# Unread matmuls placed in TensorE's waits during the first quarter of an eight-core backbone step

### Which function is being tuned?

```python
for i in range(DEPTH):
    mp = adaln(c_ctx[None, :], mod_w[i], mod_b[i])[:, :, None, :]
    ms = adaln(c, mod_w[i], mod_b[i])[:, :, None, :]
    hp = rmsnorm(xp, norm_mix[i]) * (1.0 + mp[:, 1]) + mp[:, 0]
    hs = rmsnorm(xs, norm_mix[i]) * (1.0 + ms[:, 1]) + ms[:, 0]
    op, os_ = ...    # i = 0: RG-LRU mixer (scan), i = 1: chunk MLP mixer
    xp = xp + mp[:, 2] * op
    xs = xs + ms[:, 2] * os_
    hp = rmsnorm(xp, norm_ffn[i]) * (1.0 + mp[:, 4]) + mp[:, 3]
    hs = rmsnorm(xs, norm_ffn[i]) * (1.0 + ms[:, 4]) + ms[:, 3]
    xp = xp + mp[:, 5] * swiglu(hp, ffn_w_gate[i], ffn_w_up[i], ffn_w_down[i])
    xs = xs + ms[:, 5] * swiglu(hs, ffn_w_gate[i], ffn_w_up[i], ffn_w_down[i])
```

### What was edited?

Two kinds of matmuls are added whose results are not read. First, behind each of the eight first conditioning pieces (`PRE`) a fixed number of 128x512 matmuls with the piece's own weights go into bank 6. Behind the last piece they also wait for the transposes of `mod_final`. Second, after the plan is made, `warm` goes through TensorE's planned waits of over 0.8 us that end before 400 us. At the start of each it puts up to ten 256-column matmuls into a bank that the plan has free; if the wait ends on ScalarE or VectorE, it adds further ones, each batch behind a planned task of that engine. To know when a bank is free, a task now keeps what it writes (`outs`) and what held those places before (`held`). What the kernel computes is unchanged.

```diff
...
+WARM = 400.0
+PRE = (5, 6, 9, 9, 4, 4, 4, 6)
...
+        t.held = []
         for r in wr:
             if r.w is not None:
-                deps.add(r.w)
-            deps.update(r.r)
+                t.held.append(r.w)
+            t.held.extend(r.r)
+        deps.update(t.held)
...
+    def warm(self, order, fn, banks, until):
+        done = {e: [t for t in order if t.eng == e and t.dsem is None] for e in ("act", "dve")}
+        pes = [t for t in order if t.eng == "pe"]
+        pos = {t: i for i, t in enumerate(pes)}
+        out, free = [], 0.0
+
+        def idle(i, at):
+            for t in pes[i:i + 40]:
+                bank = [banks[o] for o in t.outs if o in banks]
+                c = t.calls[0]
+                if len(bank) == 1 and c[0] == "matmul" and c[2].get("start") and all(x.finish <= at for x in t.held):
+                    return bank[0], list(t.held)
+            return None, None
+
+        def add(seq, at, k, bank, deps):
+            n = Task()
+            n.eng, n.seq, n.prio, n.dur, n.func, n.nbytes, n.dsem = "pe", seq, 9, k * 0.11, None, 0, None
+            n.slack, n.outs, n.held, n.users, n.ndep = 0.0, [], [], [], 0
+            rec = RecEng()
+            for _ in range(k):
+                n.last = fn(rec, bank)
+            n.calls = rec.calls
+            n.deps = deps
+            n.start, n.finish = at, at + n.dur
+            out.append(n)
+
+        for r in order:
+            if r.eng == "pe":
+                gap = r.start - free
+                if gap > 0.8 and r.start < until and free > 14.0 and r.deps:
+                    bank, held = idle(pos[r], free)
+                    k = int(min(0.45 * gap, 1.2) / 0.11)
+                    if bank is not None and k > 0:
+                        add(r.seq, free, k, bank, held)
+                        at = free + 1.8
+                        d = max(r.deps, key=lambda t: t.finish)
+                        for t in done.get(d.eng, ()) if d.dsem is None else ():
+                            if t.finish >= at and t.finish < r.start - 0.8 and t.start < r.start and t is not d:
+                                k = int(min(0.8, 0.6 * (r.start - 0.3 - t.finish)) / 0.11)
+                                if k > 0:
+                                    add(r.seq, t.finish + 0.2, k, bank, held + [t])
+                                at = t.finish + 1.6
+                free = r.finish
+            out.append(r)
+        return out
+
...
+        if l == 0 and G == 0 and PRE and kc < 7:
+            P.group([(lambda e: e.matmul(banks[6], lhsT=wv[:, 0:128], rhs=wv[:, 512:1024], start=True, stop=True))
+                     for _ in range(PRE[kc])], rd=[wres], wr=[BANK[6]], prio=0)
         if l == 0 and G == 1 and kc == 0:
             P.lastmm = P.tasks[-1]
         if kc == last:
             mod_final(l, G, part)
+            if l == 0 and G == 0 and PRE:
+                tr = [t for t in P.tasks[-12:] if t.eng == "pe" and t.calls[0][0] == "transpose"]
+                P.group([(lambda e: e.matmul(banks[6], lhsT=wv[:, 0:128], rhs=wv[:, 512:1024], start=True, stop=True))
+                         for _ in range(PRE[7])], rd=[wres], wr=[BANK[6]], extra=tr, prio=0)
...
         order = P.schedule()
+        if WARM:
+            order = P.warm(order, lambda e, b: e.matmul(b[:, 0:256], lhsT=A["onesB"][:], rhs=A["condT"][:].rearrange("p a b -> p (a b)"),
+                                                        start=True, stop=True), P.banks, WARM)
...
```

More of the change, by code:

```diff
@@ L129 @@
     __slots__ = ("eng", "seq", "prio", "dur", "fin_lat", "func", "nbytes", "calls", "last", "deps", "users",
-                 "ndep", "ready", "slack", "start", "finish", "dsem", "tok", "know")
+                 "ndep", "ready", "slack", "outs", "held", "start", "finish", "dsem", "tok", "know")
 SETS = {"exp": ("exp", "tanh"), "gelu": ("gelu", "tanh"), "sqrt": ("sqrt",), "lnexp": ("ln", "exp")}
@@ L162, in _add @@
         t.slack = slack
+        t.outs = list(wr)
         t.eng, t.seq = eng, len(self.tasks)
@@ L340, in emit_program @@
     BANK = [Res() for _ in range(8)]
+    P.banks = {BANK[i]: banks[i] for i in range(8)}
     RSTD = [Res(), Res()]
```

### What does the profiler show before the change?

The page is one execution under the profiler, slowest core; times in us unless marked ns, Lnnn a source line. Parts: engine busy times, 40 slices in busy tenths (PEclk is TensorE's granted clock), DMA queues, the critical chain, the costliest instruction groups (busy, mean ns, idle before and its releaser), DMA issues.

```text
span 1551.7 us, 19180 instructions; the slowest of 8 cores (1532.4 to 1551.7 us)
## 1 busy us (share of the span) xinstructions
PE 1419.1 (91%) x6479; PEld 633.6 (41%) x6608; DVE 906.2 (58%) x1316; ACT 650.8 (42%) x866; POOL 225.2 (15%) x377
## 2 busy tenths in 40 slices
PE   2856998679999999999999999999999999999997
PEld 0312333234444344444444444444444444344444
DVE  1577567265868846537873364628856437744446
ACT  2596788357888625442113132632025013301023
POOL 6011003115431210011101100011110001111000
PEclk9968787789999999999999999999999999999999
DMA  9988157759653692554635664342342535984402
GB/s 177 172 162 133 34 94 175 112 84 146 101 82 59 111 215 44 86 82 82 111 61 86 112 108 80 71 76 48 54 73 34 91 61 85 188 149 84 72 1 109
DMA packets 48643, 151.51 MB, mean 98 GB/s; under 512 B 5410, under 2 KB 8994, under 8 KB 48036
## 3 DMA queue, kind: packets, MB, share of 16 engines
q0 software_dynamic: 43776, 133.32, 52.2%
q1 hardware_dynamic: 4772, 16.96, 3.5%
HBM read 270.94 MB, written 8.42 MB: 180 GB/s over the span
## 4 chain that ended last, share of the span: by engine, by line
PE 80%; DMA 7%; issue 4%; ACT 4%; DVE 4%; POOL 0%; DVEq 0%; ACTq 0%; POOLq 0%
PE pb L110 80%; DMA ringF<-modw 3%; DMA ringF<-ffn_u 2%; ACT h L105 1%; DMA ringF<-ffn_d 1%; ACT reg L105 1%; ACT L105 1%; DMA x_fm<-xin 1%; DVE tmpn L112 1%; DVE x_fm L112 1%; DVE FS L116 1%; DMA tff<-lru_w_out 0%; ACT FS L105 0%; DMA ringM<-lru_in 0%; DMA ringM<-lru_w_out 0%
## 5 line engine op out<-in xcount | busy, mean ns | idle before, releaser
L110 PE MATMUL pb<-h,ringF 128*128 128x512 bf16 x2566 | 592.7, 385 | 18.3 <-ACT h L105 9.4
L110 PEld LDWEIGHTS pb<-h,ringF 128*128 128x128 bf16 x2624 | 257.8, 99 | 333.3 <-issue 48.0
L112 DVE SCALAR_TENSOR_TENSOR x_fm<-pb,modT,x_fm 128x512 f32<-128x512 f32 (+1 forms) x264 | 192.7, 733 | 194.2 <-PE pb L110 189.3
L110 PE MATMUL pb<-FS,ringF 128*128 128x512 bf16 x1282 | 295.5, 385 | 7.0 <-DMA ringF<-ffn_d 2.8
L105 ACT ACTIVATE tff<-pb 128x512 f32<-128x512 f32 x176 | 104.8, 595 | 392.7 <-PE pb L110 392.4
L112 DVE SCALAR_TENSOR_TENSOR tff<-tff,pb 128x512 f32<-128x512 f32 x176 | 120.3, 684 | 168.7 <-ACT tff L105 168.7
L110 PEld LDWEIGHTS pb<-FS,ringF 128*128 128x128 bf16 x1312 | 128.9, 99 | 164.2 <-issue 23.6
L116 DVE TENSOR_TENSOR FS<-tff,pb 128x512 bf16<-128x512 f32 x176 | 120.4, 685 | 72.8 <-PE pb L110 70.2
L105 ACT ACTIVATE h<-x_fm 128x1024 bf16<-128x1024 f32 (+2 forms) x86 | 84.1, 994 | 141.7 <-DVE x_fm L112 134.0
L105 ACT ACT_TABLE_LOAD x84 | 107.8, 1283 | 81.2 <-PE pb L110 73.8
L110 PE MATMUL pb<-h,ringM 128*128 128x512 bf16 x538 | 125.6, 385 | 7.7 <-DMA ringM<-lru_in 3.9
(11 more groups left out here) (142 smaller groups left out, 1175.8 us busy)
## 6 DMA issues: line engine op xcount, KB each, us to landing
ringF<-ffn_g POOLq DMA_DIRECT2D x45, 512.0 KB, 5.8
ringF<-ffn_u POOLq DMA_DIRECT2D x45, 512.0 KB, 7.0
ringF<-modw POOLq DMA_DIRECT2D x36, 512.0 KB, 8.3
ringF<-ffn_d POOLq DMA_DIRECT2D x36, 512.0 KB, 7.0
x_fm<-xin SPq DMA_DIRECT2D x4, 2048.0 KB, 12.2
yout<-x_fm SPq DMA_DIRECT2D x12, 512.0 KB, 10.2
ringM<-lru_in POOLq DMA_DIRECT2D x20, 256.0 KB, 5.4
ringM<-lru_w_out POOLq DMA_DIRECT2D x19, 256.0 KB, 4.9
```

Of the source, the lines that this page charges most:

```text
L110: "matmul": lambda e, a, k: e.matmul(*a, **k),
L112: "scalar_tensor_tensor": lambda e, a, k: e.scalar_tensor_tensor(*a, **k),
```

### What were the times without the change?

| what | before |
|---|---|
| span of the slowest core (of all cores) | 1551.7 us (1532.4 to 1551.7) |
| TensorE matmuls busy (PE) | 1419.1 us, 91%, 6479 instructions |
| VectorE busy (DVE) | 906.2 us, 58% |
| ScalarE busy (ACT) | 650.8 us, 42% |
| ScalarE's table loads | 107.8 us, 84 of them |
| granted clock, 40 slices (tenths) | 9968787789999999999999999999999999999999 |
| PE busy, 40 slices (tenths) | 2856998679999999999999999999999999999997 |
| chain that ended last | PE 80%, DMA 7%, issue 4%, ACT 4%, DVE 4% |

### What happened to the run time?

Run time stayed within half a per cent, down by 0.39%.

The kernel after took 1536.61 us, the median of 7 runs, and the kernel before 1543.08 us, also of 7. The ratio is 0.9961 with a 95% interval of 0.9949 to 0.9973: 0.4% faster.

The account below looks back on a forecast made before the run. In the first 400 us TensorE is held by its inputs, with half clock after waits; warming gains 8 to 9 us at most, less 2 to 3 us taken back, leaving 6 us: 1537 us, range 1527 to 1547.

Parts of the forecast that it names:

- The first conditioning: Extra matmuls beside the first conditioning pieces: about 0.5 us off the transposes and 1.3 us off six matmuls, 2 us.
- The waits up to 160 us: TensorE's waits up to 160 us, filled: 0.6 us behind one ScalarE wait, some 4 us for the others together.
- the wait near 84 us: Behind ScalarE's wait, the two matmuls at 84.65 us start at a higher clock: 0.6 us off.
- The long wait near 300 us: Behind ScalarE's wait, about 2 us off the first ten matmuls from 317.67 us.
- The wait that ends on a DMA: Wait of up to 8.5 us for `ringF`: only a 1.2 us burst added, half clock from 279.93 us stays.
- Two to three us given back by bursts that stand in the way: Bursts placed by planned time delay real work by up to 1.2 us each where waits are shorter: 2 to 3 us.
- ten misplaced bursts of 1.2 us: If the plan's waits are not the chip's, ten such bursts outweigh the gain: 1548 us; slower by over 0.3% 0.17.

### Why the time came out as predicted, and which terms were wrong

The prediction said 1537 us, a gain of 6 us, and the kernel took 1536.61 us, a gain of 6.5 us (ratio 0.9961, interval 0.9949 to 0.9973). The main cause is that TensorE starts the work behind two of its waits at a higher clock: with the added matmuls of the first conditioning alone the median of the cores whose clock held was 1.65 us shorter, and with those of the long waits behind 270 us added it was another 3.30 us shorter, 4.95 us of the 6.60 us of the whole change. The terms of the prediction were right or wrong as follows.

**The first conditioning, predicted 2 us: right, if a little high (measured 1.65 us, 0.90 to 2.65).** The granted clock from 42 to 44 us was 0.50 before and 1.00 after. Core 1 of the kernel before, timeline:

```profile
38.74 1.09 PE L118 MATMUL pb<-identF,tff 128*128 128x128 f32 x4 [1.34 <-DVE tff L113]
41.87 5.05 PE L110 MATMUL pb<-h,x_fm 128*128 128x512 bf16 x16 [2.04 <-DVE h L115]
...
53.67 0.81 PE L110 MATMUL pb<-reg,x_fm 128*128 128x512 bf16 x3
```

The kernel after, core 6:

```profile
39.12 0.63 PE L118 MATMUL pb<-identF,tff 128*128 128x128 f32 x4 [0.41 <-DVE tff L113]
...
41.97 4.10 PE L110 MATMUL pb<-h,x_fm 128*128 128x512 bf16 x16 [0.38 <-DVE h L115]
...
52.82 0.81 PE L110 MATMUL pb<-reg,x_fm 128*128 128x512 bf16 x3
```

The transposes give 0.46 us, the first sixteen matmuls 0.95 us; from the transposes to the three-matmul group it is 14.93 us before and 13.70 us after. On other cores of the kernel before that stretch was up to 16.4 us, and after it was 13.7 us on all eight.

**The waits up to 160 us, predicted 0.6 us behind the wait near 84 us and 4 us for the rest: the step that failed.** The clock did rise as forecast. The kernel before, core 1, and then the kernel after, core 6 (window, length, then busy time of PE, PEld, DVE, ACT and POOL, the granted clock, DMA share, GB/s):

```profile
78.00:100.00 22.00, 12.20 (x40) 3.33 (x38) 18.24 (x28) 21.70 (x28) 1.58 (x3) 0.69 0.80 182
100.00:116.00 16.00, 10.02 (x37) 2.74 (x37) 11.55 (x21) 15.91 (x21) 2.92 (x6) 0.68 0.96 136
```

```profile
78.00:100.00 22.00, 15.26 (x98) 7.80 (x95) 18.45 (x31) 21.88 (x30) 1.59 (x3) 1.00 0.82 177
100.00:116.00 16.00, 11.40 (x77) 5.86 (x77) 11.54 (x21) 15.91 (x20) 3.18 (x6) 1.00 1.03 166
```

But ScalarE is busy 37.6 of these 38 us before and 37.8 after, so nearly all that TensorE saves is given back in its next wait for ScalarE. The start of the six matmuls at the end of this stage shows it. Before (core 1), with the middle bursts, the groups of unread matmuls from 45 to 270 us, left out (core 0), and after (core 6):

```profile
121.70 2.72 PE L110 MATMUL pb<-MS,tff 128*128 128x512 bf16 x6 [5.21 <-ACT h L105]
```

```profile
53.07 0.81 PE L110 MATMUL pb<-reg,x_fm 128*128 128x512 bf16 x3
...
121.09 2.72 PE L110 MATMUL pb<-MS,tff 128*128 128x512 bf16 x6 [4.55 <-ACT h L105]
```

```profile
120.56 2.19 PE L110 MATMUL pb<-MS,tff 128*128 128x512 bf16 x6
```

From the three-matmul group near 53 us it is 68.03 us before, 68.02 us without the middle bursts, and 67.74 us after: 0.29 us in place of the 0.6 us and most of the 4 us. With the two levels 0.50 and 1.00, means of 0.69 and 0.68 are 2 x (0.31 x 22 + 0.32 x 16) = 23.9 us at 1.2 GHz, and without them the stretch was 0.3 us shorter. The Trainium skill, page "TensorE: Matmul & The Clock Gate", section "HAM oscillation — how this bites in real kernels", counts half of the time at the low clock as lost. By that rule the stretch would have lost 12 us, an estimate; the measurement differs and decides, because here the engine that was waited for sets the pace. Behind 150 us, where TensorE was busy 72.10 of the 80 us from 170 to 250 us on core 1 of the kernel before, the middle bursts did more: from the stats matmuls (eight that sum squares for a norm) near 150 us to a matmul near 226 us that waits for VectorE the median of eight cores was 75.9 us without them and 74.2 us with them. The whole middle is 1.65 us (0.25 to 2.60) by the spans of the cores.

**The long wait near 300 us, predicted about 2 us: too small.** The prediction counted ten of the 56 matmuls behind the wait. The bursts ahead of it also warm the eight stats matmuls in front of the wait, which the sum left out. The kernel before, core 1:

```profile
289.75 2.80 PE L110 MATMUL pb<-h,onesB 128*128 128x512 bf16 x8 [2.15 <-ACT h L105]
301.64 15.37 PE L110 MATMUL pb<-h,ringF 128*128 128x512 bf16 x56 [9.10 <-ACT h L105]
```

With the bursts the stats matmuls take 1.89 us, and the 56 matmuls 13.42 us on core 6 of the kernel after and 12.51 us on a core of the run without the middle bursts: 0.9 us and 2 to 2.9 us. Measured over the whole run it is 3.30 us (2.55 to 4.30). Little gives it back, since TensorE is busy 15.98 of the 16 us from 308 to 324 us on core 1 of the kernel before.

**The wait that ends on a DMA, predicted unchanged: right.** Behind 11.08 us of waiting for a conditioning piece the eight stats matmuls took 3.48 us on core 6 after, as they took 3.59 us on core 1 before. A burst at the start of this wait did not hold the clock to its end.

**Two to three us given back by bursts that stand in the way: not found where a burst was looked at.** That the three parts, 1.65, 1.65 and 3.30 us, make up the 6.60 us of the whole is no evidence of it: each is measured net of such delays, and the middle is what is left of the whole. Single places are evidence. Near 300 us, where unread matmuls ran until the real ones started (300.89 us on core 6 of the kernel after), the start was 10.99 us behind the start of the stats matmuls, the same as on core 6 of the kernel without any added matmul, where those eight took 1.89 us as well and TensorE stood idle for 9.10 us. Near 120 us they also ran up to the real ones, and these started 1.11 us behind the start of ScalarE's `h` in both kernels (121.70 less 120.59 us on core 1 before, 120.56 less 119.45 us on core 6 after). One burst did stand in the way. Core 1 of the kernel before, then core 6 of the kernel after:

```profile
223.70 0.59 PE L110 MATMUL pb<-h,x_fm 128*128 128x512 bf16 x2
224.13 0.60 PE L118 MATMUL pb<-identF,tff 128*128 128x128 f32 x4
226.35 0.38 PE L110 MATMUL pb<-h,x_fm 128*128 128x512 bf16 x1 [1.61 <-DVE stfm L113]
```

```profile
221.87 0.59 PE L110 MATMUL pb<-h,x_fm 128*128 128x512 bf16 x2
222.30 0.82 PE L110 MATMUL pb<-condT,onesB 128*128 128x256 bf16 x6
222.96 0.60 PE L118 MATMUL pb<-identF,tff 128*128 128x128 f32 x4
224.52 0.38 PE L110 MATMUL pb<-h,x_fm 128*128 128x512 bf16 x1 [0.96 <-DVE stfm L113]
```

The transposes start 1.09 us behind the two matmuls instead of 0.43 us, but the matmul that waits for VectorE starts 2.65 us behind them in both, so the delay did not reach it. On all eight cores of the kernel after the transposes are as late (1.08 to 1.09 us), and that matmul starts 2.64 to 2.65 us behind, as on all eight cores without any added matmul. The other bursts were not taken one by one.

So that the total was met to 0.4 us is in part luck: the middle counted for 4.6 us and gave 1.65 us net, the long wait gave 1.3 us more than was counted, and of the 2 to 3 us that were taken off none is seen at the places above. The prediction's way to a slower kernel, ten misplaced bursts of 1.2 us, is not what happened; by its own terms, 12 us less a gain of 8 to 9 us, it would have ended at 1546 to 1547 us and not at the 1548 us that it names.

### What carries over to other kernels?

Price a cold matmul, one that runs at half clock, only where TensorE itself is the path: if another engine is busy throughout the stretch, a higher clock turns into a longer wait for it, 0.3 us gained for 24 us at half clock here. Matmuls nobody reads paid best ahead of long stretches of TensorE's own work behind a long wait, and in a kernel that plans its order, batches tied to the tasks of the engine that is waited for filled such a wait without a delay of the work behind it. At a wait of 11 us that ends on a DMA, one burst at its start did nothing for the work behind it; whether batches paced by something else would was not tried.

### What did the runs show of the hardware that was not expected?

The paced batches did not hold the clock through the long wait near 300 us; they mostly brought it back before the real work began. The kernel after, core 6, timeline, then windows (length, busy, clock, DMA share, GB/s):

```profile
291.62 1.25 PE L110 MATMUL pb<-condT,onesB 128*128 128x256 bf16 x10
295.11 0.92 PE L110 MATMUL pb<-condT,onesB 128*128 128x256 bf16 x7 [2.23 <-ACT h L105]
296.78 4.14 PE L110 MATMUL pb<-condT,onesB 128*128 128x256 bf16 x17 [0.75 <-ACT h L105]
```

```profile
296.00:300.00 4.00, 3.24 (x15) 0.51 0.00 0
300.00:304.00 4.00, 3.98 (x14) 0.63 0.01 2
```

Behind a burst of ten, 2.23 us idle and a batch of seven the clock was at 0.51 from 296 us, the last batches ran at half speed (17 matmuls in 4.14 us, where seven took 0.92 us), and the first of the 56 were still cold: 13.42 us. Core 0 of the run without the middle bursts, the same wait:

```profile
300.96 3.88 PE L110 MATMUL pb<-condT,onesB 128*128 128x256 bf16 x17 [0.74 <-ACT h L105]
305.07 12.51 PE L110 MATMUL pb<-h,ringF 128*128 128x512 bf16 x56 [0.23 <-ACT h L105]
```

Here the clock fell too (0.50 from 302 to 304 us), but it was back at 1.00 before the 56 matmuls began, and they took 12.51 us. In the kernel after it fell to 0.50 on all eight cores, on seven inside the wait and on core 4 just as the 56 began. On six cores it was at 1.00 when they began, and they took 12.42 to 12.80 us; on cores 4 and 6 it was at 0.50, and they took 14.05 and 13.42 us. Without any added matmul it was at 0.50 on all eight cores, and they took 14.75 to 15.16 us. Why the fall comes earlier on one core than on another with the same instructions stays open.
